# Hybrid encoder step on eight cores: output projection by column blocks with the cross attention's norms inside it, queries ahead of the memory's keys and values

## What was changed

Memory in SBUF is laid out anew, so that more things have buffers at once: queries, both halves of w_cq, both of w_cv and later both of w_ck, both cached key blocks, w_co. The main parts of the diff are these (the buffers' addresses are left out, and moved functions are shown once).

```diff
     def proj_tiles(self, which):
         if which == 3:
             return [(oc, bi) for bi in range(5) for oc in range(8)]
-        return [(oc, bi) for oc in range(8) for bi in range(5)]
+        return [(oc, bi) for bi in self.CROSS for oc in range(8)]
+
+    CROSS = [4, 0, 1, 2, 3]
@@ pe_proj
+            if which == 2 and n == 16:
+                self.pe_mem_turn(e)
+            if which == 2 and n == 18:
+                self.pe_norm(e, ("mem", 0), 256)
+            if which == 2 and oc == 4 and n >= 8:
+                c0, c1 = TB[self.CROSS[n // 8 - 1]]
+                self.pe_norm(e, ("c", c0), c1 - c0)
@@ dve_proj
+            if which == 2 and n == 16:
+                self.dve_mem_turn(e)
+            if which == 2 and n == 21:
+                self.dve_norm(e, ("mem", 0), "g_mem", ...)
+            if which == 2 and n >= 16:
+                c0, c1 = TB[self.CROSS[n // 8 - 2]]
+                self.dve_norm_part(e, ("c", c0), "g_cross", oc, self.h(oc, c0, c1), self.fm(self.xnc, oc, c0, c1))
@@ sp_mem
-        G["p_res"].wait_ge(e, (2, 7, 4))
+        G["a_pv"].wait_ge(e, len(self.slots()) - 1)
@@ pool_cross (in place of pool_mem, the old pool_cross and pool_proj(3))
+        G["a_pv"].wait_ge(e, len(self.slots()) - 1)
+        ... two loads of w_cq
+        for c in (2, 3, 0, 1):
+            if c == 2:
+                G["n_xn"].wait_ge(e, ("mem", 0))
+            if c == 0:
+                G["p_mm"].wait_ge(e, (2, 7, 3))
+            ... load of half c (0, 1: w_ck; 2, 3: w_cv)
+        G["c_tmm"].wait_ge(e, 3)
+        ... two loads each of ckraw and mvt
+        G["c_tmm"].wait_ge(e, 7)
+        ... two loads of w_co
@@ pe_queries (before pe_mem; out of pe_cross, where it stood behind pe_mem)
+        for n, (oc, bi) in enumerate(tiles):
...
+            if n >= 2:
+                G["q_put_act" if self.query_on_act(n - 2) else "q_put_dve"].wait_ge(e, n - 2)
+            else:
+                G["p_res"].wait_ge(e, (2, 6 + n, 3))
...
+            if n == 11:
+                self.pe_norm(e, ("c", 1536), 512)
+    def query_tiles(self):
+        return [(oc, bi) for bi in self.CROSS for oc in range(8)]
+    def query_on_act(self, n):
+        return 8 <= n < 24 or n >= 24 and n % 2 == 1
@@ act_queries
+        self.act_norm_squares(e, ("c", 1536), lambda kc: self.h(kc, 1536, 2048), 512)
+        ... copies of its tiles, and behind n == 11:
+                self.act_norm_rate(e, ("c", 1536), 512)
@@ dve_queries
+            if n in (8, 16):
+                n0, n1 = TB[2 + n // 16]
+                self.dve_norm(e, ("c", n0), "g_cross", ...)
@@ pe_mem
-        for n in range(4):
-            ... the cached keys' transposes, behind the last values
@@ pe_cross, act_cross, dve_cross (items n, head-steps it)
+                if n in (24, 26):
+                    self.pe_mem_cached(e, n // 2 - 12)
+                if 24 <= n < 28:
+                    G["c_kraw_act" if n % 2 else "c_kraw_dve"].wait_ge(e, n // 2 - 12)
+                if n in (24, 26):
+                    self.act_mem_cached(e, n // 2 - 12)
+            if it in (11, 12):
+                self.dve_mem_cached(e, it - 11)
```

More of the change, by code:

```diff
@@ L286, in place @@
[L286 to L292, removed]
+        self.mraw = at("mraw", 39232, 2048)
+        self.mT = at("mT", 41280, 2048)
@@ new lines, in place @@
+        self.mwk = [at("mwk%d" % i, 17856 + 2048 * i, 4096, BF16) for i in range(2)]
+        self.mwv = [at("mwv%d" % i, 39232 + 2048 * i, 4096, BF16) for i in range(2)]
+        self.mkT = [at("mkT%d" % i, 35008 + 1024 * i, 2048, BF16) for i in range(3)]
+        self.mvt = [at("mvt%d" % i, o, 2048, BF16) for i, o in enumerate((38080, 17856, 18880))]
+        self.ckraw = [at("ckraw%d" % i, 19904 + 1024 * i, 2048, BF16) for i in range(2)]
+        self.cwo = [at("cwo%d" % i, 39232 + 2048 * i, 4096, BF16) for i in range(2)]
@@ L568, in act_norm_rate @@
         rs = self.norm_rs(key)
-        before = ("m", 1024) if key == ("m", 2048) else self.act_norm_before
+        before = {("m", 2048): ("m", 1024), ("c", 0): ("c", 2048)}.get(key, self.act_norm_before)
         if before is not None and rs is self.rs:
@@ L604, in dve_norm_part @@
         G["n_rs"].wait_ge(e, key)
-        x = e.scalar_tensor_tensor(out=dst, in0=src, scalar=self.gain(norm, kc), in1=self.rs[:, 0:512], op0=ALU.mult, op1=ALU.mult)
+        x = e.scalar_tensor_tensor(out=dst, in0=src, scalar=self.gain(norm, kc), in1=self.rs[:, 0:src.shape[-1]], op0=ALU.mult, op1=ALU.mult)
         if kc == KC - 1:
@@ L1857, in proj_src, with pool_proj @@
         return self.fm(self.yssT if kc < 4 else self.yaT, kc % 4, c0, c1)
-    def pool_proj(self, e, which):
+    def pool_proj(self, e):
         G = self.G
[L1861 to L1876, removed]
+        w, slots, sems = self.proj_weights(2)
+        G["a_pv"].wait_ge(e, self.head_last(2))
+        for i in range(4):
+            half, rows = i % 2, i // 2
+            g = G[sems[i]]
+            e.dma_start(out=slots[i][:, :].rearrange("p (k n) -> p k n", n=512),
+                        in_=w[rows * 512:(rows + 1) * 512, half * 512:(half + 1) * 512].rearrange("(k p) n -> p k n", p=128)
+                        ).then_inc(g.sem, g.up(("p", 2)))
     def proj_w(self, which, kc, half, o):
@@ L2579, in pool_mem, with pe_mem_turn @@
                         ).then_inc(g.sem, g.up(0))
-    def pe_mem(self, e):
+        G["c_tmm"].wait_ge(e, 7)
+        wv = self.W["w_co"].rearrange("(k p) n -> p k n", p=128)
+        for half in range(2):
+            g = G["d_cw%d" % half]
+            e.dma_start(out=self.cwo[half][:, :].rearrange("p (k n) -> p k n", n=512),
+                        in_=wv[:, :, half * 512:(half + 1) * 512]).then_inc(g.sem, g.up(("p", 3)))
+    def pe_mem_turn(self, e):
         G = self.G
-        G["p_res"].wait_ge(e, (2, 7, 4))
         G["d_mraw"].wait_ge(e, 0)
@@ L2711, in pe_cross @@
             G["d_cw%d" % half].wait_ge(e, "q")
[L2712 to L2721 removed]
+            G["n_xn"].wait_ge(e, ("c", c0))
```

222 lines of the change are left out of this document (111 added, 111 removed).

## The program it belongs to

```python
def merge_groups(y_ssm, y_att, w_out):                       # output projection
    cat = jnp.concatenate([y_ssm, y_att.reshape(bsz, L, D_ATT)], axis=-1)
    return cat @ w_out
def mem_kv(mem, g_mem, w_ck, w_cv):                          # keys and values of 256 memory tokens
    m = rmsnorm(mem, g_mem)
    return (m @ w_ck).reshape(bsz, 256, 4, 256), (m @ w_cv).reshape(bsz, 256, 4, 256)
def cross_attend(h, g_cross, w_cq, w_co, mk, mv):
    q = (rmsnorm(h, g_cross) @ w_cq).reshape(bsz, L, 4, 256)
    p = jax.nn.softmax(einsum('bqhd,bkhd->bhqk', q, mk) / 16, axis=-1)
    return einsum('bhqk,bkhd->bqhd', p, mv).reshape(bsz, L, 1024) @ w_co
# one layer
h = ffn_half(x, ...)                     # first feed-forward, d_ff 2816
h = h + merge_groups(S5(u), DiffAttn(q, k, v), w_out)
h = h + cross_attend(h, ..., *mem_kv(mem))     # for the sample streams keys and values come from a cache
x = ffn_half(h, ...)                     # second feed-forward
```

## Where the time went without the edit

| what | us |
|---|---|
| three timed runs | 2000.15, 1995.24, 2225.95 (median 2000.15) |
| the profiled execution, its own time | 1992.46 |
| its span (slowest core, core 1) | 1990.9 |
| spans of all cores | 1974.0 to 1990.9 |
| the stages that the change touches, on core 1 | 1092.0 to 1391.8 |

### Profiler output for the unedited kernel

The page is one execution under the profiler, slowest core; times in us unless marked ns, Lnnn a source line. Parts: engine busy times, 40 slices in busy tenths (PEclk is TensorE's granted clock), DMA queues, the critical chain, the costliest instruction groups (busy, mean ns, idle before and its releaser), DMA issues.

```text
span 1990.9 us, 33046 instructions; the slowest of 8 cores (1974.0 to 1990.9 us)
## 1 busy us (share of the span) xinstructions
PE 1791.4 (90%) x11902; PEld 964.3 (48%) x11902; DVE 787.0 (40%) x1804; ACT 625.3 (31%) x1265; POOL 252.1 (13%) x319
## 2 busy tenths in 40 slices
PE   6999999999998699788897965797999999999998
PEld 3444345554453454667776432242344444455555
DVE  4222222431359886427775321423342213222233
ACT  4122202112032324577686013426211121111222
POOL 3111001110044711001110001000001110011000
PEclk9999999999999889899899977798999999999999
DMA  7768506551066136946656039020217690155122
GB/s 164 130 95 119 72 17 124 72 64 22 1 150 116 26 115 154 208 66 84 90 68 210 1 76 157 1 43 4 40 27 97 89 138 1 25 75 71 32 96 85
DMA packets 190876, 160.44 MB, mean 81 GB/s; under 512 B 16262, under 2 KB 174124, under 8 KB 190192
## 3 DMA queue, kind: packets, MB, share of 16 engines
q0 software_dynamic: 153248, 92.01, 34.5%
q1 hardware_dynamic: 37472, 66.33, 11.5%
HBM read 211.69 MB, written 33.59 MB: 123 GB/s over the span
## 4 chain that ended last, share of the span: by engine, by line
PE 77%; DVE 9%; ACT 5%; issue 4%; DMA 3%; DVEq 0%; SPq 0%; ACTq 0%; POOL 0%; POOLq 0%
PE pp L730 16%; PE pp L701 16%; PE pp L694 16%; PE pp L1903 6%; PE pp L997 3%; PE pp L2718 3%; PE pp L2307 3%; PE pp L2268 3%; ACT sq L562 2%; PE pp L590 1%; DVE s5xt L1402 1%; DMA ktok<-ck 1%; PE pp L2280 1%; PE pp L2276 1%; PE pp L1819 1%
## 5 line engine op out<-in xcount | busy, mean ns | idle before, releaser
L694 PE MATMUL pp<-xn,wg 128*128 128x512 bf16 (+1 forms) x1760 | 363.0, 348 | 6.9 <-DVE xn L598 5.1
L701 PE MATMUL pp<-xn,wu 128*128 128x512 bf16 (+1 forms) x1760 | 360.9, 348 | 1.4 <-DMA wu<-w_ffn_gu 1.4
L730 PE MATMUL pp<-h,wd 128*128 128x512 bf16 (+1 forms) x1760 | 332.1, 350 | 5.5 <-DVE h L801 3.9
L801 DVE TENSOR_TENSOR h<-pp,sg 128x512 bf16<-128x512 f32 (+1 forms) x220 | 134.4, 612 | 484.0 <-PE pp L701 455.9
L755 ACT ACTIVATE sg<-pp 128x512 bf16<-128x512 f32 (+1 forms) x220 | 117.4, 534 | 488.7 <-PE pp L694 481.1
L694 PEld LDWEIGHTS pp<-xn,wg 128*128 128x128 bf16 x1760 | 159.2, 98 | 173.9 <-issue 12.6
L730 PEld LDWEIGHTS pp<-h,wd 128*128 128x128 bf16 x1760 | 158.2, 98 | 172.1 <-issue 12.9
L701 PEld LDWEIGHTS pp<-xn,wu 128*128 128x128 bf16 x1760 | 159.6, 98 | 168.7 <-issue 4.1
L2367 ACT ACTIVATE P<-pp 128x512 bf16<-128x512 f32 (+1 forms) x352 | 183.0, 583 | 67.1 <-PE pp L2268 27.0
L653 POOL DMA_DIRECT2D wg<-w_ffn_gu x44 | 39.6, 899 | 838.3 <-PE pp L701 773.8
L820 DVE SCALAR_TENSOR_TENSOR hT<-pp,hT 128x512 f32<-128x512 f32 (+1 forms) x80 | 48.5, 610 | 238.2 <-PE pp L730 238.2
(11 more groups left out here) (338 smaller groups left out, 1914.5 us busy)
## 6 DMA issues: line engine op xcount, KB each, us to landing
wg<-w_ffn_gu POOLq DMA_DIRECT2D x44, 512.0 KB, 6.9
wu<-w_ffn_gu POOLq DMA_DIRECT2D x44, 512.0 KB, 8.7
hT<-hsc SPq DMA_DIRECT2D x4, 2176.0 KB, 19.8
xstg<-xp SPq DMA_DIRECT2D x16, 512.0 KB, 6.1
ktok<-ck POOLq DMA_DIRECT2D x16, 512.0 KB, 8.4
vtc<-cv POOLq DMA_DIRECT2D x16, 512.0 KB, 6.1
yp<-yst SPq DMA_DIRECT2D x16, 512.0 KB, 2.6
wd<-w_ffn_d POOLq DMA_DIRECT2D x22, 256.0 KB, 10.0
```

The lines of the kernel that those rows point to most:

```text
L694: m = e.matmul(pg[:, 0:w], lhsT=gv[:, kc, j * 128:(j + 1) * 128], rhs=self.fm(self.xn, kc, c0 - s0, c1 - s0, nc_), start=kc == 0, stop=kc ...
L701: m = e.matmul(pu[:, 0:w], lhsT=uv[:, kc, j * 128:(j + 1) * 128], rhs=self.fm(self.xn, kc, c0 - s0, c1 - s0, nc_), start=kc == 0, stop=kc ...
L730: m = e.matmul(pt[:, 0:w], lhsT=wv[:, hc, o * 128:(o + 1) * 128], rhs=self.fm(self.h1, hc, c0 - s0, c1 - s0, nc_), start=hc == 0, stop=hc ...
L801: e.tensor_tensor(out=self.fm(self.h1, hc, c0 - s0, c1 - s0, s1 - s0), in0=self.ps[2 * r + 1][:, 0:w], in1=self.sg[r][:, 0:w], op=ALU.mult ...
```

## On the chip

Run time went down by 2.3%.

The changed kernel takes 1950.32 us (median of four executions, 1949.46 to 1954.61) against 1999.61 for the kernel before. The ratio is 0.9765 with a 95% interval of 0.9741 to 0.9789, which is 47 us less. A second set of executions on the chip of the first experiments gave 0.9767 (0.9724 to 0.9811). The forecast was 1947. In some executions of either kernel the cores of one die, or of both, run longer at a lower granted clock (one of the kernel before took 2272.52 us, at 0.79 to 0.80 on one die against 0.95 on the other); ratios and profiles leave such executions out.

The account below looks back on a forecast made before the run. TensorE bounds the projections, ScalarE the cross attention; between lie late loads, norm chains and the memory's start. Terms 87.7 + 63.1 + 35.4 + 65.7 = 251.9 against 299.8, 47.9 us less; from 1995, forecast 1947, range 1932 to 1966.

Parts of the forecast that it names:

- The norms inside: Output projection: each 512-column norm among the tiles stops TensorE for 4.64 us, three 13.9; the sample's 2.6, the memory's 3.4.
- the stall at tile 24: Output projection: TensorE waits 1.6 us for residual 22, which stands behind the memory's eight multiplications on VectorE.
- the clock: Output projection: about two of five interruptions followed by the lower clock, 3 us lost, ends 0 and 8.5.
- the cover that I named: Queries: ScalarE puts away tiles 8 to 23 (27.7 us), hiding 10.8 us of VectorE multiplications; otherwise stalls up to 5.4 each.
- so I take 5.7 and 7.5: Value tiles: DMAs out of staging take 5.7 and 7.5 us beside the ckraw and mvt loads, making the values 16.5 us.
- the staging takes the place of the weights' wait: Keys and values: with weights loaded early, copies wait for staging DMAs; stage 35.4 us, saving 17.1.
- Two insertions: Cross attention: cached keys added at items 24 and 26 cost 2.0 us for each stream, 4.0 together, between 2.0 and 8.
- the start at the lower clock: Cross attention: the pause before it leaves the clock low at its start, 1.5 us, between 0 and 3.
- The rival that it stays low from tile 12 on: Output projection and queries: interruptions keep the clock at 1.2 GHz, up to 104 us lost, 2051 us; chance 0.03.
- What comes after keeps its order: Third projection and second feed-forward, behind the reworked stretch: order kept, loads with more lead, no time change counted.
- the late load: Rival: something such as w_cv loaded too late, bringing back the old wait and most of 17.1 us, 1964; chance 0.04.
- The staging's price of 12 us a landing: Rival, keys and values: outputs land after 12 us, 10.8 more; with a clock falling behind every interruption 1963; chance 0.16.

Follow-up runs that it names:

- e1: Changed kernel with all four loads of w_ck and w_cv issued only after the last query tile: stretch 264.5 us against 250.7, no ratio.
- e10: Changed kernel with the memory's load, transposes and norm moved behind the output projection: ratio 0.9819 to the kernel before, stretch 11.1 us longer.
- e5: Changed kernel with the norms of the sample and blocks 0 to 2 moved behind the output projection: ratio 0.9789 to the kernel before, stretch 6.4 us longer.
- e8: Norms behind the output projection as in e5, plus its tiles again output chunk by output chunk: ratio 0.9802 to the kernel before.
- e4: Changed kernel with eight square buffers for norms inside the output projection, block 0's norm one tile later: ratio 0.9656 to the kernel before.
- e2: Changed kernel with eight staging buffers instead of two for the memory's keys and values: ratio 0.9713 to the kernel before, stretch 7.1 us shorter.
- e3: Changed kernel, two staging buffers, loads of ckraw, mvt and w_co issued behind the last staging copy: ratio 0.9724 to the kernel before.

## Afterwards

### Why the prediction was right, point by point

**The total** was forecast at 251.9 us for the stretch on core 1 and measured at 251.6. By stage: 87.7 and 87.9, 63.1 and 62.4, 35.4 and 35.7, 65.7 and 65.6. The experiments show that this is not only the sum coming out: weights 13.8 (e1), memory's start 11.1 (e10), the norms' place 6.4 (e5), the tiles' order 4.2 (e8). That is 35.5 of the 49.3, if the steps add up, which no run shows. The rest was not tried apart. By the table the queries gave 4.0. In the kernel before, TensorE waited 3.1 us in them for copies of the tiles just done, and in the changed one 0.3, which is what the tiles' order did in the output projection. By the rows there are also the cached keys' 10.9 us out of the memory stage less the 5.8 that they and the colder start add to the cross attention, and the 7.7 us of block 3's norm on the path (the 1.7 that it takes with its own buffers are in the queries' time already). With these the sum is 52.3, 3.0 more than measured, so some of the steps overlap or a size read from rows is off. The time itself came 3.3 us above the 1947: the base of 1995 lay 4.6 below the median of 1999.61, and the saving by the medians is 49.3 instead of 47.9.

**Output projection.** The norms inside (4.64 forecast, 4.53 measured for block 0), the stall at tile 24 (1.6 and 1.52) and the clock (3 and 3.4) came as worked out. That two norms would be followed by the lower clock was a guess; core 1 and most cores bore it out, and core 5 did not. Small sizes were off: the short tiles took 6.3 us instead of 5.7, since six of the eight ran at the lower clock, the sample's norm 2.92 instead of 2.63, the transposes 1.75 instead of 2.1. What the forecast took as given, that a norm must cost 4.5 us, was the largest thing left on the table (e4).

**Queries.** Forecast 63.1, measured 62.4 on every core. No run takes away the cover that I named, ScalarE putting away tiles 8 to 23 while VectorE multiplies. e10 shows at another place what the lack of one costs: multiplications ahead of a copy, 2.96 us.

**Keys and values.** The step "so I take 5.7 and 7.5" was wrong in both sizes and right only in its sum, which was luck. The DMA of n = 3, issued 0.3 us after the first of the loads, landed in 2.2 us and held the copy up for 2.33. That of n = 5, issued when four were under way, took 9.77 in the chain of waits:

```profile
1277.99 9.77 DMA mvp<-mstg
```

With ScalarE's two waits, 2.3 and 10.0, the working gives 0.9 + 2.3 + 1.2 + 10.0 + 1.2 = 15.6. Copy 5 waited 1.0 more for its tile: 16.6, against the 16.5 forecast. Over the eight cores the stage took 33.4 to 35.8 us, and core 1 has the longest. The mechanism, that the staging takes the place of the weights' wait and that the loads beside it make it so long, is shown by e2 and e3. The estimate by the Trainium skill ("DMA: Bandwidth & Descriptors", section "Anatomy of one DMA — SWDGE (gpsimd) path"), 2.6 us for 256 KB, is for GpSimd's queue, and these outputs go by SyncE's. It lies near what the outputs took without the loads, 2.2 to 2.3 in e3 and 2.0 to 2.5 for mkp, and nearly 4 times below the 9.77 beside them. With 2.6 twice the prediction's own working gives 8.5, not the 8.7 that it states.

**Cross attention.** Two insertions took 4.80 - 2.9 = 1.9 us each against 2.0, and the start at the lower clock 1.7 (e2) against 1.5.

**The clock.** The rule of the Trainium skill ("TensorE: Matmul & The Clock Gate", section "A second HAM failure mode: psum-queue depth-cycling") says that idle times between groups of matmuls, when they are frequent enough, make the clock swing between its two levels. The prediction read it as a fall behind each of five interruptions. On core 1 the clock fell behind two of the five norms, so the trace bears the rule out in part. On core 5 it fell behind none, and where the pauses were taken away (e4) no core lost anything behind a norm. The rival that it stays low from tile 12 on is out: the stage's mean is 0.93.

**What was not forecast.** "What comes after keeps its order" hid that its time varies: the third projection took 70.3 to 74.4 us on the 16 cores of the two first profiles, with either kernel alike. It goes with the clock: 70.4 us at a mean granted clock of 0.98 (core 4 of the changed kernel), 73.9 at 0.94 (core 6). And the stretches ahead took 10.4 us longer in the profiled execution of the changed kernel (medians of the table), which makes that execution gain 37.8 us only. The repeated profile has 2.5 of it left, with the same program. Of the rivals, the late load did not happen. The staging's price of 12 us a landing, twice on the path, was not reached: one landing took 9.8 us and the other 2.2.

### What to carry to other kernels

A reduction whose producer and consumer hand over through two buffers, put into a dense matmul stream, costs a round trip for each pair, here 4.5 us for 1.7 of work. Eight small buffers took 18 us out of one stage, nearly three times what moving the norms into it had brought. When loads are moved ahead, look at what their wait was hiding: a copy that waited for an output DMA came out, and issuing the next loads behind that output was as good as giving it more buffers. The profile to compare is the stage over all cores, since the ends of single executions differ by more than some of the steps.

### What the runs showed of the hardware that I had not expected

A 256 KB output took 2.0 to 2.8 us to land where the loads were issued behind it (e3). With up to five loads of 512 KB or 1 MB each in flight on another queue it took 7.0 to 10.6 us on core 1 (the changed kernel and e2). And the lower clock does not come behind every interruption: with the same program and the same pauses the output projection took 84.7 us on core 5, at a mean granted clock of 0.97, and 87.7 to 89.3 on the others, at 0.92 to 0.94. Without the pauses (e4) it took 69.1 to 69.8 on all.
